# Up projection of the feed-forward blocks by seven products of quarter matrices, with sums of input quarters kept in DRAM

## The chip, the cores and the metric
The kernel runs on one core of one Trainium2 chip. The metric is the device time of one launch in microseconds, the median of several runs. A core has TensorE for matrix products (PE in the profile; PEld is its weight load), VectorE (DVE), ScalarE (ACT), GpSimd (POOL), and SyncE (SP), whose queue starts most transfers here. ACT can start transfers too.

## The reference
Two layers of a decoder over 1056 tokens (1024 of a prompt, 32 of eight samples), all in float32. The part that matters here is the feed-forward of each layer:

```python
hf = jnp.einsum('btd,df->btf', rmsnorm(x, nf_pre), w_up)      # 1024 -> 4096
f  = jnp.einsum('btf,fd->btd', jnp.square(jax.nn.relu(hf)), w_down)   # 4096 -> 1024
x  = x + rmsnorm(f, nf_post)
```

## The kernel before
**Number format.** Every operand of a large product is kept as two fp32r tensors, a rounded high part and the rest as low part: `hh`, `hl` for the normed input (128 partitions x 8 x 1056), `hidh`, `hidl` for the hidden rows, and the slots `wh[:, 0:2]`, `wl[:, 0:2]` and the extra slot `cw` for weights of 128x1024. One product is three matmuls: high times high, high times low, low times high.

**Blocks.** The 4096 hidden columns are cut into 8 blocks of 512. Each block has an up part (`ups`) and a down part. In a Python loop over the two layers, block 0 stands alone, blocks 1 to 6 are a hardware loop on every engine (`Fori`), and block 7 (`ups`, `down_first`, `down`) ends the layer.

- *Up part:* four weight tiles; each is applied to all 1056 tokens in three groups of 352, over 8 slices of the inner dimension (`dense`, matmuls of line 1991). DVE takes each result with relu and the scale `rinv` (line 1747), ACT squares it (1176) and rounds it to `hidh` (1180), DVE makes `hidl` (1766).
- *Down part of blocks 0 to 6:* seven products of quarter matrices instead of eight (`downs`, table `PRODUCTS`, matmuls of line 2487 with 264 columns). The block's weight is cut in quarters `a11`, `a12`, `a21`, `a22`, the hidden tensor in `b11` to `b22`. Each product is four units of 12 matmuls, one for each pair of PSUM banks, in the order `TURN`; DVE takes every unit from PSUM and adds it to the running sum in `z` (`take`, lines 1777 and 1779). Sums of hidden quarters are made by DVE (`less`, 1760) and rounded by ACT (`high_sum`), sums of weight quarters by POOL.
- *Weights:* before a product runs, its weight must be rounded into a free slot and its low part made. POOL does both for most (`split_one`, lines 685 and 687), ACT rounds four of the down weights (`high_down`, 1194) and POOL makes their low part (`low_one`, 701). A slot becomes free (`wfree`) when the product that used it ends, and the other slot covers one product meanwhile.
- *Transfers:* SP loads weights (lines 598, 605) when the semaphore `split` says that the buffer was used up. The residual `x` lies in DRAM as `x_spill` from before the feed-forward to its end.

The order on each engine is written out by hand; engines meet only at semaphores. The instructions of one queue run strictly in order, so a wait holds everything behind it.

## Time and profile before

| | us |
|---|---|
| median of 3 runs | 2558.09 (2558.03 to 2558.55) |
| the profiled execution, its own time | 2556.82 |
| its span in the trace | 2555.0 |
| TensorE busy | 2509.7 (98%) |
| DVE / ACT / POOL busy | 1397.3 / 795.3 / 963.2 |
| mean granted TensorE clock | 0.998 of full speed |
| DRAM read / written | 158.85 / 23.11 MB |

Matmuls overlap in their pipeline, so the duration of one (285 ns with 264 columns) is longer than its share of the time; stage times below are taken from the start of one stage to the start of the next. A released engine is named with what released it; "issue" is a wait for nothing that the profile can name.

### The profile page before, as it was taken

How to read it: one execution, taken by the hardware profiler on the slowest of the kernel's cores; microseconds unless marked ns; L12 is line 12 of the kernel's file. 1: busy time of each engine (PE TensorE's matmuls, PEld its weight loads, DVE VectorE, ACT ScalarE, POOL GpSimd, SP SyncE). 2: the span in 40 equal slices, each digit the busy share in tenths (PEclk: the TensorE clock that was granted, in tenths of full speed). 3: DMA queues.
4: the chain of work that ended last, by engine and by line, in shares of the span. 5: the costliest groups of instructions: out<-in, count | busy, mean ns of one | idle time of the engine just before them, and what ended most of it. 6: DMA issues, size and time to landing. Idle time of an engine off the chain costs nothing.

```text
span 2555.0 us, 45179 instructions
## 1 busy us (share of the span) xinstructions
PE 2509.7 (98%) x17828; PEld 2264.7 (89%) x17828; DVE 1397.3 (55%) x1966; ACT 795.3 (31%) x1281; POOL 963.2 (38%) x443
## 2 busy tenths in 40 slices
PE   8999999999999999999999999999999999999998
PEld 6996666988999999999989866669899999999998
DVE  5546666358346445643664566662684455345526
ACT  3125555234112111211441255551431112112214
POOL 2431000215664565455214300003065655664541
PEclk9999999999999999999999999999999999999999
DMA  6114332221111011010331153323211110111013
GB/s 229 44 38 127 90 88 83 110 83 60 67 50 47 35 52 63 22 61 33 135 118 42 40 135 89 87 67 118 85 51 66 50 66 16 66 49 57 25 42 144
DMA packets 99962, 187.12 MB, mean 73 GB/s; under 512 B 30704, under 2 KB 43184, under 8 KB 99824
## 3 DMA queue, kind: packets, MB, share of 16 engines
q1 hardware_dynamic: 97120, 176.83, 21.2%
q0 software_dynamic: 2560, 8.39, 1.2%
q8 instruction: 93, 1.52, 0.2%
q14 instruction: 45, 0.37, 0.0%
q10 hardware_dynamic: 144, 0.00, 0.0%
HBM read 158.85 MB, written 23.11 MB: 71 GB/s over the span
## 4 chain that ended last, share of the span: by engine, by line
PE 81%; issue 7%; DVE 5%; ACT 3%; POOLq 2%; POOL 1%; DVEq 1%; SPq 1%; DMA 0%; ACTq 0%
PE psum L1991 37%; PE psum L2487 21%; PE psum L2181 3%; PE psum L1976 3%; PE psum L2207 3%; PE psum L2193 2%; PE psum L2084 2%; PE psum L2228 2%; PE psum L2021 1%; ACT z L1010 1%; DVE stat L1569 1%; PE psum L2514 1%; PE psum L2264 1%; PE psum L2241 1%; PE psum L2239 1%
## 5 line engine op out<-in xcount | busy, mean ns | idle before, releaser
L1991 PE MATMUL psum<-hh,wh 128*128 128x352 f32 x2064 | 668.8, 324 | 0.8 <-DVE z L1419 0.8
L1991 PE MATMUL psum<-hh,wl 128*128 128x352 f32 x2064 | 662.8, 321 | 0.0
L1991 PE MATMUL psum<-hl,wh 128*128 128x352 f32 x2064 | 662.7, 321 | 0.0
L685 POOL TENSOR_TENSOR wh<-raw,ones 128x1024 fp32r<-128x1024 f32 x106 | 205.4, 1937 | 539.8 <-PE psum L1991 429.1
L2487 PE MATMUL psum<-hidh,wh 128*128 128x264 f32 x1344 | 384.6, 286 | 7.3 <-issue 4.1
L1991 PEld LDWEIGHTS psum<-hh,wh 128*128 128x128 f32 x2064 | 387.9, 188 | 2.6 <-issue 1.7
L1991 PEld LDWEIGHTS psum<-hl,wh 128*128 128x128 f32 x2064 | 388.5, 188 | 0.8
L1991 PEld LDWEIGHTS psum<-hh,wl 128*128 128x128 f32 x2064 | 387.5, 188 | 0.0
L2487 PE MATMUL psum<-hidl,wh 128*128 128x264 f32 x1344 | 383.7, 285 | 0.0
L2487 PE MATMUL psum<-hidh,wl 128*128 128x264 f32 x1344 | 382.8, 285 | 0.0
L1779 DVE TENSOR_TENSOR z<-psum,z 128x528 f32<-128x528 f32 x360 | 246.0, 702 | 129.4 <-PE psum L2487 129.4
L687 POOL TENSOR_TENSOR wl<-raw,wh 128x1024 fp32r<-128x1024 f32 x106 | 272.7, 2573 | 15.1
L2487 PEld LDWEIGHTS psum<-hidh,wh 128*128 128x128 f32 x1344 | 253.6, 189 | 10.6 <-issue 8.3
L2487 PEld LDWEIGHTS psum<-hidh,wl 128*128 128x128 f32 x1344 | 254.1, 189 | 0.0
L2487 PEld LDWEIGHTS psum<-hidl,wh 128*128 128x128 f32 x1344 | 253.7, 189 | 0.0
L1747 DVE SCALAR_TENSOR_TENSOR z<-psum,rinv 128x1056 f32<-128x1056 f32 x56 | 70.4, 1257 | 323.9 <-PE psum L1991 322.1
L1176 ACT ACTIVATE z<-z 128x1056 f32<-128x1056 f32 x56 | 60.7, 1088 | 583.9 <-DVE stat L1751 575.6
L1766 DVE TENSOR_TENSOR hidl<-z,hidh 128x1056 fp32r<-128x1056 f32 (+1 forms) x126 | 168.2, 1338 | 61.1 <-ACT hidh L1180 58.8
L1180 ACT ACTIVATE hidh<-z 128x1056 fp32r<-128x1056 f32 (+1 forms) x126 | 111.9, 890 | 215.3 <-DVE z L1760 211.9
L758 POOL DMA_INDIRECT z<-cache_k,krows x32 | 31.1, 973 | 375.3 <-DVE cn L1605 371.0
L1760 DVE TENSOR_TENSOR z<-z 128x528 f32<-128x528 f32 (+1 forms) x98 | 134.9, 1378 | 18.3 <-ACT z L1176 15.9
L701 POOL TENSOR_TENSOR wl<-sacc,wh 128x1024 fp32r<-128x1024 f32 x28 | 76.3, 2726 | 134.6 <-ACT wh L1194 134.6
(286 smaller groups left out, 4231.8 us busy)
## 6 DMA issues: line engine op xcount, KB each, us to landing
raw<-wst SPq DMA_DIRECT2D x104, 512.0 KB, 3.4
z<-cache_c SPq DMA_DIRECT2D x352, 64.0 KB, 1.9
x<-x_spill SPq DMA_DIRECT2D x4, 4224.0 KB, 14.5
t<-wst SPq DMA_DIRECT2D x56, 256.0 KB, 4.0
raw<-cache_c SPq DMA_DIRECT2D x160, 64.0 KB, 1.9
x_spill<-x SPq DMA_DIRECT2D x2, 4224.0 KB, 13.8
x_spill<-x SPq DMA_DIRECT2D x6, 1408.0 KB, 5.2
cn<-wst SPq DMA_DIRECT2D x28, 256.0 KB, 3.3
```

The costliest lines, as they stand in the source:

```text
L685: pool.tensor_tensor(wh[:, s, :], src, ones[:, 0:1].to_broadcast([P, TW]), ALU.mult)
L687: pool.tensor_tensor(wl[:, s, :], src, wh[:, s, :].bitcast(F32), ALU.subtract).then_inc(split.sem, 1)
L701: pool.tensor_tensor(wl[:, s, :], src, wh[:, s, :].bitcast(F32), ALU.subtract).then_inc(split.sem, 1)
L1180: act.activation(hid_of(t, hidh)[:, ks, :], src[:, ks, :], ACT.Copy).then_inc(hid_h.sem, 1)
L1760: return dve.tensor_tensor(out[:, ks, :], a[:, ks, :], b[:, ks, :], ALU.subtract)
L1766: dve.tensor_tensor(hid_of(t, hidl)[:, ks, :], src[:, ks, :], hid_of(t, hidh)[:, ks, :].bitcast(F32), ALU.subtract).then_inc(hid_l.sem, 1)
L1779: ins = dve.tensor_tensor(part, dn_banks(u), part, ALU.add)
L1976: ins = pe.matmul(bank3(u, g), w, m[:, k, cols(g)], start=(first and n == 0), stop=(last and n == 2))
L1991: ins = pe.matmul(bank3(u, g), w[:, s, o:o + P], m[:, k, cols(g)], start=(k == 0 and n == 0), stop=(k == kk - 1 and n == 2))
L2181: ins = pe.matmul(ps[2 * e + h][:, 0:w], qs[e][0:KQ, u, tok(j)], keys[0:KQ, 2 * (u % 2) + e, 512 * h:512 * h + w], start=True, stop=not last)
L2207: ins = pe.matmul(ps[6][64 * e:64 * e + 64, 0:P], vals[:, kb, (2 * u + e) * VD:(2 * u + e) * VD + VD], pts[2 * e + kb // 4][:, kb % 4, :], ...
L2487: ins = pe.matmul(psum[:, 2 * u + q, 0:HW], w[:, o:o + P], m[:, t, k * HB + q * HW:k * HB + q * HW + HW], start=(fresh and k == 0 and n == ...
```

## The change
The up part of blocks 1 to 7 of each layer is done by seven products of quarters as well. Let the input be cut in four: inner half (`kh` 0 or 1, 4 slices of 128 each) by token half (`nh` 0 or 1, 528 tokens each).

- **Products.** The table `UPS` names for each product the weight slot, the input quarter, one of two sets of four PSUM banks, and whether the sum starts anew. Each product is two units of 24 matmuls with 264 columns: 336 matmuls in a block instead of 288 with 352 columns.
- **Input sums.** The products with token half 1 need sums of input quarters, `T_1` to `T_4`, and the plain quarter `B_22`. There is room for one version of each in `hh`/`hl` at a time. All five are kept in DRAM (`hq`, high and low part), and ACT loads them over the used quarter: five loads of 2 x 1056 KB in each block, each behind a wait for the product that used the quarter last.
- **Making the sums.** In the down part of block 0 of each layer. SP stores `B_22`, waits for that store, loads four quarters of `x_spill` (into the memory of `hh` and `hl`, token half 1, seen as `x2` and `hl_raw`), ACT scales them by the gain (`gained`), DVE and POOL subtract, SP stores two of the raw results (`tq`), ACT rounds (`high_t`) and DVE makes the low part (`low_t`) of `T_1` and `T_2`; `T_3` and `T_4` follow in the up part of block 1, from the raw results loaded again.
- **Results.** ACT copies three of the products out of PSUM (`copies`), DVE adds the others (`added`), and applies relu and `rinv` (`relu_of`, `last_relu`).
- **Weights.** 12 slot fills in a block (`N_BODY`) instead of 10. ACT rounds all of them; POOL makes the low part of nine, DVE of three (`low_weight`: fills 2, 3 and 5). POOL now makes the sums for the up weights too, but rounds none except `cw`. The up quarters share the buffers of the down quarters (`u11` is `a21`, `u12` is `a12`, the sum `us4` is `a11`).
- `TURN` becomes (0, 3, 2, 1); `down_first` of block 7 takes its inputs by halves in another order.

Core of the diff:

```diff
+UPS = [(2, 0, 1, 1, True), (0, 0, 0, 0, True), (1, 1, 1, 0, False), (0, 0, 1, 1, False),
+       (1, 1, 0, 1, True), (0, 1, 1, 0, False), (1, 0, 1, 0, False)]
...
+        with nc.sbuf_tensor("hl_raw", [P, KD, TOK], F32) as hl_raw:
+            pass
         hl = sb("hl", [P, KD, TOK], F32R)
...
# SP, down part of block 0
+                quarter_in(u22, up1, 1, 1, up_q)
+                splits(1)
+                quarter_in(u21, up1, 1, 0, up_q)
+                sp.wait_ge(hl_new.sem, at.whole(hl_new, KD))
+                keep(B_22, 1, hq3_out)
...
+                sp.wait_ge(hq3_out.sem, at.value(hq3_out))
+                sp.dma_start(part_of(hl_raw, 0, 1), part_of(xs, 0, 0)).then_inc(xa_in.sem, 16)
+                sp.dma_start(part_of(x2, 0, 1), part_of(xs, 0, 1)).then_inc(xa_in.sem, 16)
+                sp.dma_start(part_of(hl_raw, 1, 1), part_of(xs, 1, 1)).then_inc(xb_in.sem, 16)
+                sp.dma_start(part_of(x2, 1, 1), part_of(xs, 1, 0)).then_inc(xb_in.sem, 16)
+                sp.wait_ge(tr_dve.sem, at.value(tr_dve, 2))
+                sp.dma_start(flat(tq[0]), part_of(x2, 0, 1)).then_inc(hq1_out.sem, 16)
...
+                splits(4)
+                quarter_in(u11, up1, 0, 0, up_a11)
+                sp.wait_ge(t_lo.sem, at.value(t_lo, 1))
+                keep(T_1, 0, hq1_out)
+                splits(6)
+                quarter_in(u12, up1, 0, 1, up_a12)
+                sp.wait_ge(tr_pool.sem, at.value(tr_pool, 1))
+                sp.dma_start(flat(tq[1]), part_of(x2, 1, 1)).then_inc(hq3_out.sem, 16)
...
+                sp.wait_ge(t_lo.sem, at.value(t_lo, 2))
+                keep(T_2, 1, hq3_out)
...
# ACT, down part of block 0 (hidden_parts)
                     high_sum(3, two, 0, b12)
+                    gained(hl_raw, 0, 1, 0, xa_in)
+                    gained(x2, 0, 1, 0, xa_in)
                     high_sum(1, both, PH, b11)
                     at.step(s2_new)
                     act.wait_ge(s2_new.sem, at.value(s2_new))
                     high_down(0, 3, a21)
+                    gained(hl_raw, 1, 1, 1, xb_in)
                     high_sum(2, both, 2 * PH, b12)
+                    gained(x2, 1, 1, 1, xb_in)
...
# ACT, first half of the up part (first = block 1)
+                    new_sum(s2_new)
+                    weight(1, u21)
+                    copies(0, 1, 1, 1)
...
+                    load(B_22, 0, hq1_in, 2)
+                    copies(1, 0, 0, 0)
+                    new_sum(s4_new)
+                    weight(2, us4)
+                    copies(2, 0, 0, 1)
+                    if first:
+                        act.wait_ge(hq3_out.sem, at.whole(hq3_out, 80))
+                        load_raw(0, 1, hq3_in, 6)
+                    else:
+                        load(T_3, 1, hq3_in, 6)
...
+                    weight(3, u12)
+                    if first:
+                        load_raw(1, 0, hq1_in, 8)
+                        act.wait_ge(hq3_in.sem, at.value(hq3_in))
+                        high_t(1, 2, None, 0)
+                    else:
+                        load(T_4, 0, hq1_in, 8)
+                    new_sum(s3_new)
+                    weight(4, u21)
```

## Rows read from the trace of the kernel before
**Rows 1.** The page: busy time of each engine; lines of the chain that ended last.
```profile
PE 2509.7 (98%) x17828; PEld 2264.7 (89%) x17828; DVE 1397.3 (55%) x1966; ACT 795.3 (31%) x1281; POOL 963.2 (38%) x443
...
PE psum L1991 37%; PE psum L2487 21%; PE psum L2181 3%; PE psum L1976 3%; PE psum L2207 3%; PE psum L2193 2%; PE psum L2084 2%; PE psum L2228 2%; PE psum L2021 1%; ACT z L1010 1%; DVE stat L1569 1%; PE psum L2514 1%; PE psum L2264 1%; PE psum L2241 1%; PE psum L2239 1%
```
**Rows 2.** Busy time by stretch: one block's up part, its down part, both.
```profile
743.18:788.97 45.79, 45.79 (x290) 45.79 (x290) 14.77 (x15) 6.74 (x7) 28.60 (x13) 1.00 0.14 51
788.97:830.21 41.24, 41.13 (x339) 40.93 (x337) 29.33 (x37) 9.79 (x10) 22.05 (x9) 1.00 0.13 46
743.18:830.21 87.03, 86.92 (x626) 86.72 (x625) 44.10 (x52) 16.52 (x17) 50.64 (x22) 1.00 0.14 49
```
**Rows 3.** Chain in order of time: end of block 0 (both layers), next up part.
```profile
632.43 23.69 PE psum L2487 x192
656.12 45.81 PE psum L1991 x288
...
1897.40 25.16 PE psum L2487 x192
```
**Rows 4.** Groups by shape: matmuls of the up and down parts.
```profile
L1991 PE MATMUL psum<-hh,wh 128*128 128x352 f32 x2064 | 668.8, 324 | 0.8 <-DVE z L1419 0.8
...
L2487 PE MATMUL psum<-hidh,wh 128*128 128x264 f32 x1344 | 384.6, 286 | 7.3 <-issue 4.1 <-DVE z L1777 1.8
```
**Rows 5.** Timeline of POOL in one block: rounding a weight, a sum of quarters.
```profile
743.42 1.89 POOL L685 TENSOR_TENSOR wh<-raw,ones 128x1024 fp32r<-128x1024 f32 x1 [1.45 <-PE psum L1991]
...
747.80 2.39 POOL L710 TENSOR_TENSOR sacc<-sacc,t 128x1024 f32<-128x1024 f32 x1
```
**Rows 6.** Timeline of ACT in one block: a square, a rounded weight.
```profile
756.14 1.09 ACT L1176 ACTIVATE z<-z 128x1056 f32<-128x1056 f32 x1 [23.43 <-DVE stat L1751]
...
801.18 1.06 ACT L1194 ACTIVATE wh<-sacc 128x1024 fp32r<-128x1024 f32 x1
```
**Rows 7.** Timeline of DVE in one block: a quarter sum, a low part.
```profile
715.82 2.90 DVE L1760 TENSOR_TENSOR z<-z 128x528 f32<-128x528 f32 x1
...
721.35 1.26 DVE L1766 TENSOR_TENSOR hidl<-z,hidh 128x1056 fp32r<-128x1056 f32 x1 [0.17 <-issue]
```
**Rows 8.** Timeline of DVE, POOL, ACT and SP in block 0 of layer 1.
```profile
631.63 2.54 DVE L1777 COPY z<-psum 128x528 f32<-128x528 f32 x4
...
595.51 4.21 POOL L710 TENSOR_TENSOR sacc<-sacc,t 128x1024 f32<-128x1024 f32 x1 [67.93 <-DMA t<-wst]
...
628.64 2.50 POOL L701 TENSOR_TENSOR wl<-sacc,wh 128x1024 fp32r<-128x1024 f32 x1 [6.34 <-ACT wh L1194]
...
615.14 1.18 ACT L1180 ACTIVATE hidh<-z 128x528 fp32r<-128x528 f32 x2
...
627.52 1.04 ACT L1194 ACTIVATE wh<-sacc 128x1024 fp32r<-128x1024 f32 x1
...
586.89 0.34 SPq L605 DMA_DIRECT2D t<-wst  x1
...
617.37 0.98 SPq L598 DMA_DIRECT2D raw<-wst  x2
```
**Rows 9.** DMA issues: KB of each, median us from issue to landing.
```profile
x<-x_spill SPq DMA_DIRECT2D x4, 4224.0 KB, 14.5
...
t<-wst SPq DMA_DIRECT2D x56, 256.0 KB, 4.0
```
**Rows 10.** One line's instructions: a transfer issued by ACT, duration in ns.
```profile
L826 ACTq DMA_DIRECT2D gpre<-pre x1: 398/398/398, 0.8 to 0.8; - x1
```
**Rows 11.** Stretches with transfers: last columns are clock, DMA share, GB/s.
```profile
2496.00:2511.00 15.00, 15.00 (x97) 15.00 (x96) 6.28 (x5) 6.26 (x6) 4.42 (x3) 1.00 0.81 324
828.00:832.00 4.00, 4.00 (x32) 4.00 (x31) 1.44 (x3) 0.00 (x0) 2.53 (x2) 1.00 0.87 288
```
**Rows 12.** TensorE in layer 2's block 0: a wait; the stretch behind it with its clock.
```profile
1897.40 0.56 PE L2487 MATMUL psum<-hidh,wh 128*128 128x264 f32 x1 [2.06 <-issue]
...
1898.00:1900.00 2.00, 2.00 (x11) 0.50 0.01 4
```

More of the change, by code:

```diff
@@ L67 @@
 PH = 4
-HIDS = 9
+HIDS, HIDS_BODY = 9, 7
+UPS = [(2, 0, 1, 1, True), (0, 0, 0, 0, True), (1, 1, 1, 0, False), (0, 0, 1, 1, False),
+       (1, 1, 0, 1, True), (0, 1, 1, 0, False), (1, 0, 1, 0, False)]
+UH = 2 * len(UPS)
+T_1, T_2, B_22, T_3, T_4 = range(5)
 G_MIX_PRE, G_MIX_POST, G_FFN_PRE, G_FFN_POST, G_Q, G_C, G_V, NGAIN = 0, 8, 16, 24, 32, 34, 35, 39
@@ L223, in build @@
         s4 = raw[:, 0, :]
+        u11, u12, u21, u22, us4 = a21, a12, raw[:, 0, :], raw[:, 1, :], a11
         b11, b12 = z[:, 8:10, 0:HB], z[:, 8:10, HB:TOK]
@@ L622, in _, with quarter_in @@
-                for t in range(8):
-                    up_in(base + 8 * SB + t, t, (-5, -6)[t] if t < 2 else t - 1)
-                at.step(split, 8)
+                def quarter_in(dst, tile, row, col, done, after=None):
+                    src = [wst[l, tile + (2 * row + e)] for e in range(2)]
+                    if after is not None:
+                        splits(after)
+                    for e in range(2):
+                        sp.dma_start(dst[:, TW // 2 * e:TW // 2 * e + TW // 2],
+                                     src[e][:, TW // 2 * col:TW // 2 * col + TW // 2]).then_inc(done.sem, 16)
@@ L1237, in _, with gained @@
-                hidden()
+                    at.step(dn_a11, 32)
+                    at.step(wfree, N_DN + 1)
+                    high_t(1, 0, hq3_out, 48)
+                def gained(src, kh, nh, gains_at, loaded):
+                    act.wait_ge(loaded.sem, at.whole(loaded, 32))
+                    for k in range(4):
+                        part = src[:, 4 * kh + k, HB * nh:HB * nh + HB]
+                        ins = act.activation(part, part, ACT.Copy,
+                                             scale=gn[:, G_FFN_PRE + gains_at * 4 + k:G_FFN_PRE + gains_at * 4 + k + 1])
+                    ins.then_inc(xq_new.sem, 1)
@@ new lines, in high_t, with load @@
+                def high_t(kh, n, stored, so_far):
+                    if stored is not None:
+                        act.wait_ge(stored.sem, at.whole(stored, so_far))
+                    act.activation(part_of(hh, kh, 1), part_of(hl_raw, kh, 1), ACT.Copy).then_inc(t_hi.sem, 1)
+                def load(t, kh, done, free):
+                    act.wait_ge(up_full.sem, at.value(up_full, free))
+                    for n, m in enumerate((hh, hl)):
+                        act.dma_start(part_of(m, kh, 1).bitcast(F32), flat(hq[t, n])).then_inc(done.sem, 16)
+                    at.step(done, 32)
@@ new lines, in load_raw, with copies @@
+                def load_raw(t, kh, done, free):
+                    act.wait_ge(up_full.sem, at.value(up_full, free))
+                    act.dma_start(part_of(hl_raw, kh, 1), flat(tq[t])).then_inc(done.sem, 16)
+                    at.step(done, 16)
+                def copies(f, st, row, half):
+                    for u in range(2):
+                        act.wait_ge(up_full.sem, at.value(up_full, 2 * f + u + 1))
+                        act.activation(quarter(8 + 2 * row + u, half), up_banks(st, u), ACT.Copy).then_inc(up_act.sem, 1)
@@ L1238, in _ @@
+                first_half(False)
+                last_hid(0, 1, b12)
+                weight(5, u22)
+                for row, half, part in ((0, 0, b11), (1, 1, b22), (1, 0, b21)):
+                    square_of(part)
+                    last_hid(row, half, part)
+                at.step(up_full, UH)
                 act.wait_ge(fsq_free.sem, at.value(fsq_free))
@@ L1854, in block_of @@
-                    low(3)
-                    for m in range(UNITS_DOWN if not last else 4):
-                        if last and m == 2 and l < DEPTH - 1:
+                    low_weight(2, us4)
+                    low_weight(3, u12)
+                    for u in range(2):
+                        added(3, 1, 0, 1, u)
+                    relu_of(b12, 1)
+                    for u in range(2):
+                        added(4, 1, 0, 0, u)
+                    relu_of(b11, 0)
+                    low_weight(5, u22)
@@ new lines, in block_of @@
+                    at.step(dn_hi, 5)
+                    added(5, 0, 1, 1, 0)
+                    low(0, 1, b12)
+                    added(5, 0, 1, 1, 1)
+                    relu_of(b22, 1)
+                    low(0, 0, b11)
+                    last_relu(0)
+                    last_relu(1)
+                    at.step(up_full, UH)
+                    at.step(up_act, 6)
+                    low(1, 1, b22)
+                    low(1, 0, b21)
+                    for m in range(4):
+                        if m == 2 and l < DEPTH - 1:
```

597 lines of the change are left out of this document (429 added, 168 removed).

## The prediction
> **What bounds the kernel.** The page comes first: TensorE is busy 98% of the span, and the up and down matmuls alone hold 58% of the chain [rows 1]. Then the chain in order of time: from 656.12 on, the up part of a block takes 45.8 us without a gap, and the down part follows at once [rows 3]. The busy times of one block say the same: TensorE 86.9 of 87.0 us, DVE 44, ACT 17, POOL 51 [rows 2]. So in the steady blocks only matmul time counts, and the other engines have half their time free. Block 0 is different: what the chain shows last there are waits for weights and for DVE, and in the change this is where new work is put.
>
> **What it removes.** Both parts now have the same form. A down part is 336 matmuls with 264 columns (7 products x 4 units x 12) and takes 41.24 us; an up part is 288 matmuls with 352 columns and takes 45.79 us [rows 2, 4]. That is 122.7 and 159 ns for each; an up part of 7 x 2 x 24 = 336 matmuls of 264 columns must also take 41.24. Gain: 4.55 us for each of 14 blocks, **63.7 us**. Nothing else that is removed lies on the path.
>
> **Steady blocks (2 to 7 of each layer, 12 up parts).** A product takes 5.89 us. I follow every gate with t = 0 at the start of the up part, so products start at 0, 5.9, 11.8, 17.7, 23.6, 29.5, 35.3 and the down part at 41.2.
> - *Load of the engines:* ACT gets 12 weights x 1.06, 4 squares and 7 roundings x 1.09, 6 copies of about 0.6 (two of 528 elements took 1.18) and 10 issues x 0.40: about 32 us of 82.5 [rows 6, 8, 10]. POOL gets 9 low parts, 8 sums and twice the rounding of `cw`: 19 x 2.4 + 2 x 1.9 = 49, a gain of nothing and a loss of nothing against 51 [rows 2, 5]. DVE gets 34 units x 0.64 (four took 2.54) and some 20 instructions on SBUF of 1.26: about 47 [rows 7, 8]. None becomes the bound by its sum.
> - *Weights:* a slot is free at the end of product n-2, and product n starts 5.9 later. ACT 1.06, POOL 2.5, semaphores 0.3: 3.9, slack 2.0 [rows 6, 8]. Beside a working DVE a POOL instruction took up to 4.21 [rows 8]; that would leave 0.3. The fills that are made from a sum made just before (the fourth of the down part) have 1.2, as now.
> - *The fourth product (start of sum st1, t = 23.6)* has the tightest DVE path. At 17.7 ACT copies (0.8), issues two transfers (0.8), rounds `u12` (1.06): 20.5. DVE's low part takes 1.2, then `added` 0.7, and it must be done by 23.5: slack 1.0. POOL's sum of down quarters starts when `a11` has landed, 4 us after 15.1 [rows 9], so it runs about 19 to 21.5. The row of 2.90 us for a sum of 528 elements, where one of 1056 elements takes 1.26, shows that DVE can wait out a POOL instruction when both work on SBUF [rows 7]. Then the slack is gone, no more. Bounds for this: 0 and 2.4 us a block (a whole POOL instruction, [rows 5]); I take 0.25, near the lower end, since the slack covers the case that I worked out.
> - *Input sums:* the transfer of a residual of 4.33 MB took 14.5 us [rows 9]. The stretch with such a transfer shows 324 GB/s at a share of 0.81, the one with rows of 2 KB 288 at 0.87 [rows 11]; at full share that is 400 and 331. With 2112-byte rows I take 370 and 2 us of latency, as the trace has no such transfer. `B_22` (2.16 MB, wanted at 17.7) is issued at 6.8: lands at 14.7. `T_3`, issued at 18.5 behind `a11` and beside `a12`: 27.7, wanted at 29.5. `T_4`, issued at 24: 18.5 + 2 + 4.85 MB / 370 = 33.6, wanted at 35.3. `T_1`, `T_2` have 40 us. All hidden, with 1.7 us left for `T_4`.
>
> Sum for steady blocks: 12 x 0.25 = **3 us** (0 to 29).
>
> **Block 0.** Now its third product ends at 632.4, when DVE has taken the first unit of it and `wh` was rounded at 627.5 [rows 3, 8]. In the change ACT may round that weight only after two calls of `gained` on residual quarters, and these stand at the end of a row of transfers on SP:
> 1. The low part of the sum `s4` frees `raw` at 617.4, where SP goes on [rows 8]. POOL waited from the first issue at 586.9 to 595.5 for eight loads; it now waits for four of them and can start 3 us earlier: 614.
> 2. SP then issues `u21` and the store of `B_22`, 2.7 MB: lands at 614 + 2 + 7.2 = 623.3.
> 3. Only then it issues the residual quarters. Half of 4.33 MB: 623.5 + 2 + 6.5 = 632.
> 4. ACT: 8 activations of 528 elements x 0.59 = 4.8, rounding of the hidden sum 1.1: 638.
> 5. DVE: low part 1.25, `less` 1.3 to 2.9, first unit 0.7: 642.7. ACT and POOL have the weight at 641.8.
>
> The fourth product starts at 642.7 and not at 632.4: 10.3 us. Of `raw_t` (2112 elements, 2.3 us, twice between units) and of the fourth weight, which stands behind 4.8 us more of `gained`, I charge 1.5. Block 0: 12 us (bounds: 8, at 400 GB/s and 1 us of latency in steps 2 and 3; 17, at 331 and with DVE and POOL holding each other once more).
>
> Wait of this length costs once more. In layer 2 TensorE waited 2.06 us, and in the stretch behind it the granted clock was 0.50, the lower level of 1.2 GHz; the same 192 matmuls took 25.2 instead of 23.7 us [rows 3, 12]. So a wait that ends at a slow clock costs 1.5 us more. In both layers the weights behind it come later than the units by about that much, so I take 0.5 of it, in the 12.
>
> **Block 1.** T = 0 at its start. `T_1` and `u12` go out as one stretch of 2.7 MB, then the raw result `tq[1]`, then ACT rounds `T_2` (2.0), DVE makes its low part (2.3): about 10 us after the start, wanted at 11.8. At about the same moment SP issues the store of `T_2` (2.16 MB) and two weight quarters (1.05 MB), and ACT the load of `B_22` (2.16 MB), which is wanted at 17.7. Issued alone at 11 it would land at 19; with an equal share of the engines each has half the rate: 11 + 2 + 11.7 = 24.5. **6 to 7 us** of wait at the fourth product. It repeats in small: ACT waits for the store of `T_2` before it may load the raw result, then rounds `T_3` before it rounds the fourth weight, and POOL's sums wait for quarters that stood behind the stores: sixth product +1.5 to 3.4. In the down part of block 1 ACT waits for the store of `T_4`, and the seventh weight and then POOL's sums slip: 1.5. Block 1: 11 us (bounds 3: the engines serve the load first and only the small waits stay; 17: reads and writes hinder each other).
>
> On equal shares the Trainium skill has a rule: in "DMA: Bandwidth & Descriptors", section "Issuing engines are not separate DMA queues", transfers started by ACT, SP and POOL run on the same 16 engines and interleave. By it the load meets the store as computed; separate queues would take some 5 us off each layer. No stretch of this trace has two queues with large transfers.
>
> **Rest.** In block 7 `down_first` has 36 matmuls of 352 columns, 5.7 us, before it needs the last hidden quarter; last relu 0.9, square 1.1, rounding 1.1, low part 1.25 and semaphores make 4.7. Nothing. Layer ends, attention and input part are as before.
>
> **Sum.** -63.7 + 2 x (12 + 11) + 3 = -14.7. The profiled execution took 2556.82 (span 2555.0); 2542 by its own time. The median of the runs stands 1.3 above it: **2543.4 us**, -0.6%.
>
> **Rivals.** What a measurement of this kernel can tell from no change is 0.2%, 5 us.
> - *A, the starts are hidden better (17%).* Transfers run at 400 GB/s, the load of `B_22` is served before the store, and DVE, ACT, POOL keep in step: 8 + 3 us a layer. 2558.1 - 63.7 + 22 + 1 = 2517. For it: block 0 has slack on every engine but ACT. Against: step 3 waits for step 2 whatever the rate is.
> - *B, the gain is eaten by small waits in every block (13%).* DVE meets a POOL instruction at the fourth product and at `low`, `last_relu` before the down part: 1 to 1.5 us x 12. For it: the row of 2.90; against: both have a place where POOL idles. -14.7 + 10 to 15: 2554 to 2558.
> - *C, slower, `T_4` late in every steady block (17%).* It is wanted at 35.3; it is late by 20.5 + 4.85 MB / rate - 35.3. At the 288 GB/s of the one stretch that is 2.0 us, x 12 = 24 us, and the starts grow by some 5: 2572. It decides from about 1.7 us (294 GB/s) on. Against: at share 0.87 those queues were not full.
> - *D, forecast (53%).* 2530 to 2552.
>
> **Range and chances.** D's own range is 2530 to 2552. With A and C: 2517 to 2568 holds 8 in 10. Faster by over 0.2% (below 2553): A, most of D and a third of B, 0.69. Within: 0.13. Slower: C and the tail of D, 0.18.
>
> **What the profile after would show.** Up stretches of the steady blocks of 41.2 to 41.7 us, L1991 left with 264-column groups in their place, one block every 82.5. A wait of some 10 us in block 0 of each layer at its fourth product, released by DVE or POOL, with ACT before it waiting for a transfer from `x_spill`; then a stretch at clock 0.5. A wait of about 6 us in block 1, 17.7 us into it, ended by the load of `hh`/`hl`. In steady blocks no wait over 0.5. The forecast is wrong if a steady block takes 84 us or more (B, C), if DMA share in block 1 stays at one queue's level while the load lands early (A), or if block 0 to 1 take over 17 us more each, as the queues are in order and one late store holds SP, ACT and then POOL.

## The result: slower by 2.5%, and the profile after
The changed kernel takes **2623.06 us** (median of 4 runs, 2616.68 to 2624.32), the kernel before 2558.32 (4 runs): ratio 1.0246, 95% interval 1.0229 to 1.0264. 2543.4 was forecast, so the forecast is 80 us too low, and the time lies 55 us above its range. The profiled execution has a span of 2621.5 us, 66.5 above that of before.

The page of the changed kernel: busy time of each engine, the chain's shares by engine, the costliest group of matmuls, and the landing of the loads of input quarters.
```profile
PE 2476.4 (94%) x18500; PEld 2220.4 (85%) x18500; DVE 1564.5 (60%) x2018; ACT 981.8 (37%) x1489; POOL 1028.0 (39%) x435
...
PE 64%; issue 9%; DVE 8%; POOLq 6%; ACT 4%; DMA 4%; POOL 2%; DVEq 1%; ACTq 1%; SPq 1%
...
L2913 PE MATMUL psum<-hidh,wh 128*128 128x264 f32 x1344 | 395.4, 294 | 69.5 <-POOL wl L798 30.7
...
hh<-h_quarters ACTq DMA_DIRECT2D x62, 1056.0 KB, 5.9
hl<-h_quarters ACTq DMA_DIRECT2D x62, 1056.0 KB, 8.5
```
TensorE is busy 33 us less than before [rows 1], and yet the span grew. Most waits stand at `L2913`, the matmuls of the *down* part, in which the change touched only the order `TURN` and the orders of the engines that feed it. Its idle time was 7.3 us for this group before [rows 4] and is 69.5 now; the new up part (`L2870`) has 24.6, all in block 1.

Busy time by stretch, layer 1, block 4: its up part, its down part, both. [Rows 2] are the same stretches of before.
```profile
952.53:993.26 40.73, 40.73 (x338) 40.73 (x338) 17.30 (x17) 16.14 (x18) 22.14 (x10) 1.00 0.71 253
993.26:1039.71 46.45, 42.91 (x338) 42.50 (x338) 33.62 (x38) 11.25 (x11) 31.56 (x12) 0.96 0.28 101
952.53:1039.71 87.18, 83.64 (x674) 83.23 (x674) 50.92 (x54) 27.40 (x29) 53.71 (x22) 0.98 0.48 172
```
The up part went from 45.79 to 40.73 us without a gap, 0.5 better than forecast. The down part went from 41.24 to 46.45. What one part wins the next gives back. The ten steady blocks that can be read this way (2 to 6 of each layer) take 85.8 to 87.6 us, 86.7 on average.

The chain in order of time, for four rows of this block: end of a down part, up part, POOL's sum in the down part, the rest of that part.
```profile
927.61 24.92 PE psum L2913 x192
952.53 40.73 PE psum L2870 x336
...
999.75 3.51 POOLq L814
...
1014.59 25.12 PE psum L2913 x192
```
Which engine it waits for stands in the list of TensorE's waits: us in total, times, longest.
```profile
PE psum L2913 <- POOL wl L798: 30.7, 12, 3.4
PE psum L2870 <- POOL wl L798: 23.6, 4, 8.6
PE psum L2913 <- issue: 22.2, 6, 8.1
```
The first row is the down parts of blocks 1 to 6 (12 waits of up to 3.4 us); the second is block 1, two waits in each layer; the longest of the third is block 0's fourth product.

**Where in the steady down part.** The timeline of ACT, DVE and POOL around the wait that ends at 1014.59:
```profile
996.61 1.07 ACT L1324 ACTIVATE hidh<-z 128x1056 fp32r<-128x1056 f32 x1
1009.90 1.10 ACT L1324 ACTIVATE hidh<-z 128x1056 fp32r<-128x1056 f32 x1 [12.22 <-DVE z L2078]
1010.90 1.04 ACT L1338 ACTIVATE wh<-sacc 128x1024 fp32r<-128x1024 f32 x1
...
1001.18 3.19 DVE L2084 TENSOR_TENSOR hidl<-z,hidh 128x1056 fp32r<-128x1056 f32 x1 [0.17 <-issue]
1004.30 2.54 DVE L2097 TENSOR_TENSOR z<-psum,z 128x528 f32<-128x528 f32 x4
1006.76 4.20 DVE L2078 TENSOR_TENSOR z<-z 128x1056 f32<-128x1056 f32 x2
...
999.78 3.48 POOL L813 TENSOR_TENSOR raw<-raw 128x1024 f32<-128x1024 f32 x1 [1.40 <-DMA raw<-wst]
1003.47 2.66 POOL L817 TENSOR_TENSOR cw<-raw,ones 128x1024 fp32r<-128x1024 f32 x1 [0.21 <-issue]
1006.27 2.40 POOL L819 TENSOR_TENSOR cw<-raw,cw 128x1024 fp32r<-128x1024 f32 x1
1012.02 2.35 POOL L798 TENSOR_TENSOR wl<-sacc,wh 128x1024 fp32r<-128x1024 f32 x1 [3.34 <-ACT wh L1338]
```
Read it backwards. TensorE waits for POOL's low part of the eighth weight (1012.02). POOL waited 3.34 us for ACT, which rounds that weight at 1010.90. ACT sat idle for 12.22 us, with the weight's sum ready, because a rounding of the hidden sum `b11` stands ahead of it in ACT's queue. That sum was waiting for DVE (`less`, 1006.76), and DVE makes it only after all four units of the second down product (1004.30). So three queues in order made one late sum into a late weight.

The rows show a second thing on the same path. DVE's low part at 1001.18 took 3.19 us and the first of the two sums at 1006.76 took 3.03 (the row holds both), where the same instructions take 1.25 elsewhere in this trace; both began while a step of POOL's sum for the next up part was running, and both ended 1.1 us after the POOL instruction beside them. By an estimate from these durations DVE lost 3.7 us here, about as much as the whole wait. Order and this meeting of DVE and POOL act together.

That also makes two kinds of steady blocks. In five of the ten POOL's sum waits 1.4 to 2.8 us for its weight quarter; DVE's two sums then take 4.2 us or more, and TensorE has one wait of 3.0 to 3.4 us. In the other five POOL's sum waits 0.3 to 0.9 us and the two sums take 2.4; TensorE then waits three times, in block 5 1.13 us for DVE's unit (the row), 1.60 for POOL's low part and 0.93 for DVE again, and no slow clock follows:
```profile
1093.26 0.39 PE L2913 MATMUL psum<-hidh,wh 128*128 128x264 f32 x1 [1.13 <-DVE z L2097]
```
Down parts of the first kind take 46.3 to 46.9 us, those of the second 45.1 to 45.7.

**Block 0.** SP's load of the residual, ACT's scaling, and the fourth product's first matmul:
```profile
626.40 0.39 SPq L678 DMA_DIRECT2D hl_raw<-x_spill  x1
...
634.37 2.62 ACT L1387 ACTIVATE hl_raw<-hl_raw,gn 128x528 f32<-128x528 f32 x4 [2.08 <-DMA x<-x_spill]
...
645.26 0.56 PE L2913 MATMUL psum<-hidh,wh 128*128 128x264 f32 x1 [7.56 <-issue]
```
**Block 1.** From 674.64 to 730.75, 56.1 us for an up part that takes 40.7. First its stretch, then the three waits in it (2.67, 1.01, 8.59 us), then what stood before the last of them on ACT, DVE and POOL.
```profile
674.64:730.75 56.11, 43.84 (x337) 43.24 (x336) 28.65 (x19) 20.39 (x21) 34.20 (x12) 0.91 0.79 280
```
```profile
689.13 0.39 PE L2870 MATMUL psum<-hh,wh 128*128 128x264 f32 x1 [2.67 <-POOL wl L798]
702.00 0.36 PE L2870 MATMUL psum<-hh,wh 128*128 128x264 f32 x1 [1.01 <-DVE z L2194]
716.67 0.59 PE L2870 MATMUL psum<-hh,wh 128*128 128x264 f32 x1 [8.59 <-POOL wl L798]
...
706.57 1.97 ACT L1395 ACTIVATE hh<-hl_raw 128x2112 fp32r<-128x2112 f32 x1 [6.59 <-DMA hl_raw<-t_quarters]
708.44 1.04 ACT L1338 ACTIVATE wh<-raw 128x1024 fp32r<-128x1024 f32 x1
...
700.78 2.69 POOL L813 TENSOR_TENSOR sacc<-sacc,t 128x1024 f32<-128x1024 f32 x1 [9.15 <-DMA sacc<-wst]
...
709.03 4.27 POOL L827 TENSOR_TENSOR sacc<-sacc,t 128x1024 f32<-128x1024 f32 x1 [0.16 <-issue]
713.46 3.15 POOL L798 TENSOR_TENSOR wl<-raw,wh 128x1024 fp32r<-128x1024 f32 x1 [0.16 <-issue]
```
The long wait is at the sixth product. Its weight was rounded at 708.4; POOL then still had a sum of down quarters to finish, as a weight quarter had landed 9.15 us after POOL began to wait for it.

**The account**, from the starts of the up parts in the two chains, measured from the same earlier stage:

| per layer, change against before | forecast | measured, layer 1 / 2 |
|---|---|---|
| to the start of block 2 (blocks 0 and 1) | +18.5 | +33.2 / +37.8 |
| block 2 to block 7, five blocks | -21.5 | -1.5 / -2.2 |
| block 7 | -4.3 | -2.4 / -2.5 |

The rest of the 66.5, 4 us, lies ahead of and between these stages.

### The profile page after: what moved, and what is told of

It is laid out like the page before. It is cut to its first block, busy times and chain, and to the rows that moved or that the text cites. A ratio compares the mean times of both kernels' runs of the same rounds, so it can differ in the third digit from the quotient of the medians.

```text
span 2621.5 us, 47149 instructions
## 1 busy us (share of the span) xinstructions
PE 2476.4 (94%) x18500; PEld 2220.4 (85%) x18500; DVE 1564.5 (60%) x2018; ACT 981.8 (37%) x1489; POOL 1028.0 (39%) x435
## 4 chain that ended last, share of the span: by engine, by line
PE 64%; issue 9%; DVE 8%; POOLq 6%; ACT 4%; DMA 4%; POOL 2%; DVEq 1%; ACTq 1%; SPq 1%
PE psum L2870 18%; PE psum L2913 12%; PE psum L2378 11%; PE psum L2568 3%; PE psum L2363 3%; PE psum L2594 3%; DMA h_quarters<-hl 2%; PE psum L2580 2%; PE psum L2471 2%; PE psum L2615 2%; POOLq L821 2%; POOLq L814 2%; POOLq L818 1%; PE psum L2408 1%; POOL wl L798 1%
## 5 line engine op out<-in xcount | busy, mean ns | idle before, releaser
L2913 PE MATMUL psum<-hidh,wh 128*128 128x264 f32 x1344 | 395.4, 294 | 69.5 <-POOL wl L798 30.7
L2870 PE MATMUL psum<-hh,wh 128*128 128x264 f32 x1344 | 384.9, 286 | 24.6 <-POOL wl L798 23.6
L2913 PE MATMUL psum<-hidl,wh 128*128 128x264 f32 x1344 | 391.1, 291 | 0.0
L2913 PE MATMUL psum<-hidh,wl 128*128 128x264 f32 x1344 | 390.2, 290 | 0.0
L2870 PE MATMUL psum<-hh,wl 128*128 128x264 f32 x1344 | 383.6, 285 | 0.0
L2870 PE MATMUL psum<-hl,wh 128*128 128x264 f32 x1344 | 383.4, 285 | 0.0
L2913 PEld LDWEIGHTS psum<-hidh,wh 128*128 128x128 f32 x1344 | 261.9, 195 | 77.5 <-issue 56.9
L2870 PEld LDWEIGHTS psum<-hh,wh 128*128 128x128 f32 x1344 | 255.4, 190 | 25.7 <-POOL wl L798 24.5
L2913 PEld LDWEIGHTS psum<-hidl,wh 128*128 128x128 f32 x1344 | 262.2, 195 | 0.0
L2913 PEld LDWEIGHTS psum<-hidh,wl 128*128 128x128 f32 x1344 | 262.0, 195 | 0.0
L2870 PEld LDWEIGHTS psum<-hl,wh 128*128 128x128 f32 x1344 | 255.5, 190 | 0.0
L2870 PEld LDWEIGHTS psum<-hh,wl 128*128 128x128 f32 x1344 | 255.4, 190 | 0.0
L2378 PE MATMUL psum<-hh,wh 128*128 128x352 f32 x720 | 235.1, 326 | 6.9 <-DVE wl L1693 3.3
L2378 PE MATMUL psum<-hh,wl 128*128 128x352 f32 x720 | 231.1, 321 | 0.0
L2378 PE MATMUL psum<-hl,wh 128*128 128x352 f32 x720 | 230.9, 321 | 0.0
L798 POOL TENSOR_TENSOR wl<-raw,wh 128x1024 fp32r<-128x1024 f32 x40 | 104.8, 2620 | 189.8 <-ACT wh L1338 189.5
```

Of the source, the lines that this page charges most:

```text
L798: pool.tensor_tensor(wl[:, s, :], src, wh[:, s, :].bitcast(F32), ALU.subtract).then_inc(split.sem, 1)
L2378: ins = pe.matmul(bank3(u, g), w[:, s, o:o + P], m[:, k, cols(g)], start=(k == 0 and n == 0), stop=(k == kk - 1 and n == 2))
L2870: ins = pe.matmul(psum[:, up_bank(st, u) + q, 0:HW], w[:, o:o + P], m[:, 4 * kh + k, nh * HB + q * HW:nh * HB + q * HW + HW], start=(fresh ...
L2913: ins = pe.matmul(psum[:, 2 * u + q, 0:HW], w[:, o:o + P], m[:, t, k * HB + q * HW:k * HB + q * HW + HW], start=(fresh and k == 0 and n == ...
```

## Experiments
Unless a diff says otherwise, each starts from the changed kernel. Ratios are against the kernel before, run on the same chip; the experiments ran on several chips, so small differences are to be read by the ratios. Kernels with the changed one's block 0 as it is reach block 1 of layer 1 after 139.8 to 143.6 us, counted from a fixed matmul of an earlier stage: differences of 3 us there say nothing.

**weight8_first.** ACT rounds the eighth weight ahead of the hidden sum.
```diff
-                    high_sum(1, both, PH, b11)
                     new_sum(s2_new)
                     weight(8, a21)
+                    high_sum(1, both, PH, b11)
```


> Only ACT's order in the body: the eighth weight is rounded before the third hidden sum. Theory ORDER: in each of the 12 down parts of blocks 1 to 6 TensorE waits about 3.5 us at its fourth product, because the eighth weight stands behind a hidden sum on ACT that DVE makes only after all four units of the second product; 1.6 us of slow clock follow. With the weight first, the wait falls to what the third product's unit on DVE leaves, some 0.5 us, and the slow clock goes: down parts of 46.0 become 42 us, the whole 2623 - 12 x 4 = 2575. Rival TRANSFERS: the five loads a block and DVE and POOL on the same memory stretch the down part; then no order helps, within 5 us of 2623.


Measured: 2605.96 us, ratio 1.0194 (1.0173 to 1.0216). 17 us gained; steady blocks take 84.1 to 84.9 us, the first of each layer 86.5.

**less_early.** The other end of the same dependency: DVE makes the sum ahead of the second product's units.
```diff
                         low(0, both, b11)
                         dve.drain()
-                        low(3, both, b12)
-                        take(1, TURN)
                         less(b11, b12, b11, both).then_inc(h_sum.sem, 1)
+                        take(1, TURN[:2])
+                        low(3, both, b12)
+                        take(1, TURN[2:])
```


> Only DVE's order in the body: the sum of hidden quarters that the eighth weight indirectly waits for is made right after the low part of b11, before the units of the second product, and the low part of the fourth hidden row goes between those units. ORDER: ACT gets its sum about 6 us earlier, the eighth weight is then gated by its free slot alone; the waits at the third, fourth and fifth product go too: down parts of 41.5 to 42, the whole 2567 to 2577. TRANSFERS: no change.


Measured: 2601.44 us, 1.0164 (1.0147 to 1.0181); steady blocks take about 84.0 (83.7 to 85.7). Waits of TensorE in this kernel (its down part is L2914):
```profile
PE psum L2914 <- DVE z L2097: 15.7, 22, 1.9
PE psum L2914 <- POOL wl L798: 5.7, 4, 1.8
```
The waits for POOL's low part fell from 30.7 to 5.7 us. The direction is right, but the gain is only 22 us. What comes next are waits for DVE's units (first row; 11.8 us before this edit): in block 4 DVE's low part and sum still take 2.89 and 2.77 us beside POOL's sum, where 1.25 is their time alone.

**both_orders.** Both edits.


> Both edits. ORDER: not the sum of the two, since they remove the same wait: 2565 to 2575. TRANSFERS: no change. If they did remove two different waits, 2540.


Measured: 2604.52 us, 1.0169 (1.0152 to 1.0186): together no better than either. One row of the waits:
```profile
PE psum L2914 <- POOL wl L798: 16.6, 8, 4.9
```
ACT is no longer late, and in part of the blocks POOL is. In its queue a sum of up quarters (`sum_1(u21, u22)`) stands ahead of the eighth weight's low part; in block 2 that sum waits 3.10 us for its quarter, and TensorE then 2.89 for the low part. Over the ten steady blocks the waits for POOL's low part add up to 8.9 us and those for DVE's units to 9.9; the longest of the row, 4.9, is in block 1.

**less_and_pool_late.** DVE's early sum, and POOL's sum moved behind the low parts of three weights, one step between each.
```diff
                     low_one(1, a11)
-                    sum_1(u21, u22, up_q, dn_full, PH)
                     low_one(0, a21)
                     sum_3(a21, a22)
                     low_one(1, a21)
+                    ups_sum = sum_1_steps(u21, u22, up_q, dn_full, PH)
+                    next(ups_sum)
                     low_one(0, a22)
+                    next(ups_sum)
+                    low_one(1, a12)
+                    next(ups_sum)
                     next_ups()
-                    low_one(1, a12)
...
```


> In the body: DVE's early sum as in less_early, and on POOL the three steps of the sum for the next up part go behind the low parts of the eighth, ninth and tenth weight instead of ahead of the eighth. ORDER, second part: with DVE's order mended (84.0 us a block) the rest stands on POOL, where the eighth weight's low part waits for a sum whose quarter lands late behind the loads of input sums: blocks of 82.6 to 83.2, the whole 2601 - 12 x 1 = 2589. Rival: POOL is not what is left, DVE's units are; 2598 to 2604.


Measured: **2570.15 us**, 1.0033 (1.002 to 1.0045), 53 us below the changed kernel and 19 better than expected. The shortest of its blocks, its up and its down part:
```profile
2382.08:2463.80 81.72, 81.72 (x675) 81.72 (x674) 48.62 (x54) 27.59 (x29) 52.67 (x21) 1.00 0.52 184
```
TensorE is busy for all 81.72 us, at full clock. The ten steady blocks take 81.7 to 83.4 us, 82.4 on average, against 87.03 [rows 2]: 4.6 us gained, as the forecast's 4.55. Every down part takes 41.02 without a wait. So the place of these DVE and POOL instructions is the steady blocks' part of the miss. The edit does two things at once, and no run parts them: nothing stands ahead of the low part, and POOL's sum no longer runs beside DVE's low part and sum, which take 1.25 us each again. POOL's edit without DVE's was not run. What is left are waits in the up part: for DVE before the fifth product in two blocks (up to 0.85 us) and, in six of the ten, of 0.2 to 1.0 us before the sixth for a load of an input quarter.

**before_late_sum.** The test the other way: in the kernel *before*, DVE's last hidden sum is put behind all four units of the second product, as the change has it.


> The kernel before, with one edit in the blocks' body: DVE makes the last sum of b11 behind all four units of the second down product and not behind two. ORDER: also without the new up part this delays the hidden sum on ACT and the weight behind it. The units end 2.9 us later and the weight had 1.2 to 2 us of slack: 1 to 1.5 us of wait a block, maybe a slow clock: 2559 + 12 x 1.3 = 2575. If the sum's place does nothing by itself, 2559.


Measured: 2584.15 us, 1.0092 (1.0075 to 1.0109). Its blocks take 88.99 us against 87.03, each with one wait for DVE:
```profile
PE psum L2490 <- DVE z L1779: 18.7, 12, 1.6
```
The same move costs 2 us a block there, where the changed kernel has lost over 4. The wait is also another one. TensorE goes on at 902.89 when DVE has taken the third product's first unit; the eighth weight's low part was ready at 901.57. DVE was late since its next sum had taken 2.90 us beside POOL's low part. So the place of the sum costs by itself, but this run does not show the path over the weight.

**loads_small.** Each load of an input quarter moves 8 of 528 columns; the sums of input quarters that the products use are then not the right ones.


> Left out: each of the five loads of a block brings 8 columns of 528; every wait and all full stores stay. ORDER: steady blocks don't change (86.7 us), block 1 loses the collision of one load with the store of T_2, 5 us a layer: 2610 to 2615. Rival TRANSFERS: the loads slow DVE, ACT or POOL or the weights' transfers in steady blocks: down parts get shorter by over 1 us each, below 2600.


Measured: 2609.32 us, 1.0193 (1.0176 to 1.021). Steady blocks take 85.5 us, 1.2 less; block 1's up part takes 55.9, as with whole loads. So traffic of the loads costs 1 us a block. In block 3 the weight quarter of POOL's sum now lands in time (the sum waited 1.37 us for it with whole loads), and DVE's two sums take 2.41 us and not 4.19. And these loads are not what block 1 waits for; its two loads of raw results were whole in this run.

**stores_small.** The stores of `T_1` to `T_4` move 8 columns, and the loads read `B_22` in their place (wrong sums again).


> Left out: the stores of T_1 to T_4 write 8 columns of 528, and the loads read B_22 in their place (full size); every wait stays. COLLISION and CHAIN: the load of B_22 in block 1 meets no store and lands in 8 and not 13 us, ACT waits no longer for the stores of T_2 and T_4: block 1 gets 12 to 15 us shorter in each layer, steady blocks stay: 2593 to 2599. Rival: the stores are hidden and block 1 waits for ACT, DVE and POOL steps: 2615 or more.


Measured: 2605.72 us, 1.0194 (1.0171 to 1.0218). Block 1's up part falls from 56.1 to 47.4 us; steady blocks are unchanged. The one wait left in it:
```profile
711.70 0.42 PE L2872 MATMUL psum<-hh,wh 128*128 128x264 f32 x1 [5.06 <-POOL wl L800]
```
In layer 2 the up part falls from 57.1 to 46.7. Less traffic and shorter waits of ACT and SP for a store come together here; the run does not part them.

**b22_store_early.** SP stores `B_22` ahead of the loads of `u22` and `u21`.


> Only SP's order in block 0: the store of B_22 goes out before the two weight quarters that wait for POOL, 16 us earlier, so the loads of the residual quarters wait only for the end of the up part (about 619 instead of 626). Theory CHAIN: the 11 us wait at block 0's fourth product hangs on these loads: it shrinks by 7 us and everything behind it moves with it: 2623 - 2 x 7 = 2609. Rival DVE: the wait hangs on DVE and POOL holding each other up, and nothing changes by more than 2 us.


Measured: 2619.23 us, 1.0229 (1.0205 to 1.0253), a gain of 4 and not of 14, and not clear of noise: the two kernels' runs overlap, and block 1 of layer 1 begins 1.0 us later than in the changed kernel. The residual's load was issued at 618.9 and not at 626.4, yet ACT scaled it only at 632.9, as it waited for DVE with another instruction ahead.

**gained_later.** In addition ACT rounds the fourth and fifth product's weights ahead of the calls of `gained`.


> The early store of B_22, and ACT in block 0 rounds the fourth and fifth weight before it scales the residual quarters. Theory CHAIN (one serial chain of stores, loads and their small steps runs through blocks 0 and 1 and sets when block 2 starts): the wait at block 0's fourth product goes from 11 us to about 4, but the steps of the input sums end no sooner, and block 1 waits the longer: the whole stays within 5 us of 2619. Rival LOCAL (each wait costs only what stands before it on its own engine): block 0 gets 7 us a layer shorter and nothing is given back: 2605.


Measured: 2614.14 us, 1.0221 (1.0204 to 1.0238). Block 1 begins 6.5 us earlier in layer 1 than in b22_store_early (5.5 than in the changed kernel), and little of it is left in the whole.

**pool_waits.** In block 0 POOL waits for all four quarters before its first sum, as before.


> POOL waits in block 0 for all four down quarters before its first sum, as the kernel before did. Theory PORT (DVE and POOL hold each other when both work on SBUF): POOL's first sum then starts behind DVE's low parts of the input, which take 1.25 us each again and not 2.0, and TensorE's wait of 3 us for a weight's low part in block 0's up part goes: 5 us sooner at the start of the down part; of it 0 to 5 us a layer stay in the end, 2613 to 2623. Rival: POOL is 2 us later and the whole 2 to 4 us slower.


Measured: 2631.27 us, 1.0277 (1.026 to 1.0294). 8 us worse. DVE's five low parts of the input take 6.2 us again and not 10.0, as POOL's sum no longer runs beside them, but the later POOL costs more than that gives.

**block1_order.** In block 1 ACT rounds its next weights ahead of each wait for a store or a raw load.


> ACT's order in block 1 alone: the third and fourth weight are rounded ahead of the waits for the stored T_2 and the loaded raw result, the sixth and seventh ahead of the waits for the stored T_3 and T_4. If ACT's in-order waits hold the weights up: block 1's up part 56 to 50 or 51 us (the sixth product still needs T_3, 5 us late), its down part 47 to 45; 2623 - 2 x 7 = 2609. If the chain of stores and loads itself is what ends last, within 4 us of 2623.


Measured: 2622.06 us, 1.0236 (1.0219 to 1.0253), no change; block 1's up part takes 56.5.

**all_orders.** less_and_pool_late, b22_store_early, gained_later and block1_order in one kernel.


> All edits of order together: early store of B_22, residual quarters scaled later, block 1's order, DVE's early sum, POOL's late sum. The sum of what they gave or should give alone: 2623 - 9 (start) - 14 (block 1) - 34 (steady) = 2566; if block 1 gives back what the others gain, 2580.


Measured: 2556.16 us (10 runs, 2551.08 to 2562.45), 0.9986 (0.9974 to 0.9998). The blocks from 2 to 6 take 81.7 to 83.5; the wait at the sixth product of block 1 stays:
```profile
711.53 0.59 PE L2894 MATMUL psum<-hh,wh 128*128 128x264 f32 x1 [9.56 <-POOL wl L798]
```

**all_but_block1.** all_orders without block1_order.


> The kernel with all orders mended, but with ACT's order in block 1 as the change has it. Theory 'the order in block 1 gives nothing, as it gave nothing alone': 2554 to 2558, the same as with it. Rival 'it counts once block 1 is entered earlier, as the weights are then ready before the sums': 2560 to 2566.


Measured: 2561.16 us (10 runs, 2555.51 to 2566.89), 1.0008 (0.9997 to 1.0019). 5 us more than all_orders, but on another chip, and the intervals just overlap: inconclusive.

**all_orders_small.** all_orders with stores_small (wrong sums).


> The kernel with all orders mended, and in it the stores of T_1 to T_4 cut to 8 of 528 columns, their loads reading B_22 (part of the computation is left out: the sums of input quarters used are wrong ones). Theory 'the order of three instructions in the steady blocks and the chain of stores and loads in block 1 make up the miss between them': the two gains add, block 1 begins where it did (196 us after the reference point), its up part takes 41 to 44 us, and the time is 2556 - 2 x 9 to 12 = 2532 to 2540. Rival 'the chain of block 1 is held by DVE and POOL and not by the transfers once the orders are mended': 2550 to 2556, with the wait of some 9 us for a low part of POOL still in the up part of block 1.


Measured: 2541.13 us (2538.08 to 2549.41), 0.9935 (0.9912 to 0.9959). 15 us less than all_orders, where 18 to 24 was expected for the two to add. Of the 9.56 us wait 5.9 is left:
```profile
704.93 0.59 PE L2896 MATMUL psum<-hh,wh 128*128 128x264 f32 x1 [5.89 <-POOL wl L800]
```
So the stores are a part of block 1's cost; the wait that is left is again one for POOL.

**all_and_low_first.** all_orders, and in block 1 POOL makes the sixth product's low part ahead of one sum of down quarters.
```diff
+                    if first:
+                        low_one(0, u21)
                     sum_2(a21, a11, dn_a11)
-                    low_one(0, u21)
+                    if not first:
+                        low_one(0, u21)
```


> The kernel with all orders mended, and in block 1 POOL makes the low part of the sixth product's weight ahead of its sum of down quarters. Theory 'of the 9.6 us wait in block 1 one POOL instruction of 4.35 us is only a matter of order': the wait falls to 4.5 to 6 us in layer 1 and by as much in layer 2, and the kernel takes 8 to 10 us less than all_orders on the same chip, 2546 to 2549. Rival 'DVE's low part of the stored sum, 4.5 us beside POOL, is as late': the wait stays above 8 us, no change (within 3 us).


**all_orders_again** was the comparison on the same chip.


> The same kernel as all_orders, for the comparison on the same chip: 2551 to 2562, median near 2556.


Measured: 2557.20 us (0.999, 0.9977 to 1.0003) and 2557.45 (0.9994, 0.9985 to 1.0002), 12 runs each: no difference. Yet the wait did shrink as the first theory has it, from 9.56 to 5.01 us; two rows of the new kernel's TensorE show where it went:
```profile
710.07 0.59 PE L2897 MATMUL psum<-hh,wh 128*128 128x264 f32 x1 [5.01 <-POOL wl L798]
...
719.70 0.48 PE L2897 MATMUL psum<-hh,wh 128*128 128x264 f32 x1 [2.26 <-DVE z L2221]
```
The next product now waits for DVE, which stood behind a 4.55 us low part. Block 1's up part takes 55.8 and 57.3 us in the two layers, against 56.7 and 55.9 in all_orders and 54.6 and 56.1 in its repetition. Both theories were half right: the order held POOL, and behind it DVE is late too.

## Why the prediction was wrong, step by step
- **What bounds the kernel** held for the kernel before. Carried over to the change it did not: there matmul time is 81.7 of a steady block's 86.7 us.
- **What it removes** held, and was a little small: 40.7 us for 336 matmuls of 264 columns, where 41.24 was taken from a down part; that has 0.1 us of waits in it, and even the mended kernel's, without a wait, take 41.0. The gain of the up part is 5.1 us; with the orders mended a whole block gains 4.6 on average (less_and_pool_late), and there it shows in the whole time.
- **Steady blocks, weights: this step failed.** It says that weights have a slack of 2.0 us, for a sum made just before, "the fourth of the down part", 1.2, "as now", and charges nothing for them; the 0.25 us of a steady block is for the fourth product's DVE path. It gated each weight by its slot and its quarter only. On ACT the eighth weight stands behind the rounding of `b11`. It did so before, too:
```profile
800.01 1.09 ACT L1180 ACTIVATE hidh<-z 128x1056 fp32r<-128x1056 f32 x1 [3.31 <-DVE z L1760]
801.18 1.06 ACT L1194 ACTIVATE wh<-sacc 128x1024 fp32r<-128x1024 f32 x1
```
  But there DVE made the sum behind two units of the second product and now behind all four. And on POOL a sum that waits for a transfer now stands ahead of the low part and runs beside DVE's instructions; before there was none. "As now" did not hold in either place, and the diff of DVE's and POOL's down part shows both. Measured: a steady block takes 86.7 us where 82.7 was forecast. Against the 41.0 of the mended kernel its down part loses 4.1 to 5.9 us: in five of ten blocks one wait of 3.0 to 3.4 us and the slow clock behind it, in the others three waits of 3.3 to 4.0 together. Over the blocks from 2 on that is about 43 of the 80 us. That the place of these instructions makes it is shown by less_and_pool_late; how much is their order and how much DVE and POOL holding each other is not.
- **The fourth product's DVE path** (t = 23.6, the fifth in this document's count), where the step looked for trouble, had none in the changed kernel: no wait in the up part of any steady block. In the mended one it has up to 0.85 us in two of ten blocks, of the size of the 0.25 charged.
- **Input sums** held: every load of the steady blocks is hidden, `T_4` too. loads_small shows that they still cost 1.2 us a block by delaying weight quarters that a queue then waits for; with the orders mended `T_3`'s load comes last by 0.2 to 1.0 us in six of ten blocks. Rival C, `T_4` late in every block, is excluded.
- **Block 0** held in mechanism and nearly in size at the fourth product, which starts at 645.3; 642.7 was forecast, which is 644.2 here, as this trace runs 1.5 us behind that of before ahead of the block. The chain ahead of it is the forecast's, link by link (issue of the residual's loads at 626.4, forecast 623.5; last scaling before 637). That wait is 11.3 us against before, 10.3 forecast. But block 1 began 17.0 us late in layer 1 and 19.6 in layer 2, where 12 was the term: in layer 1 the stretch behind the wait took 29.4 us and not 23.7, two more waits of 0.4 and 2.5 us and the rest the slow clock, where 2 us were charged. Step 4's cause was not the transfer alone: b22_store_early issued the residual's loads 7.5 us earlier, and its fourth product started only 2.3 earlier, since ACT's queue had a DVE wait ahead of it.
- **The slow clock behind a wait** held. The first two rows are the end of block 0's wait and the stretch behind it, at 0.50, the lower level of 1.2 GHz. The last two are the wait of a steady block of the first kind and what follows it:
```profile
642.00:646.00 4.00, 0.74 (x3) 0.77 (x4) 4.00 (x4) 3.35 (x6) 3.84 (x2) 0.50 0.00 0
646.00:650.00 4.00, 4.00 (x20) 4.00 (x19) 3.91 (x4) 4.00 (x6) 1.58 (x2) 0.50 0.01 4
...
1011.09:1014.59 3.50, 0.13 (x2) 0.01 (x1) 3.50 (x5) 1.82 (x2) 2.41 (x2) 1.00 0.00 0
1014.59:1018.59 4.00, 4.00 (x23) 4.00 (x24) 1.60 (x2) 0.75 (x1) 3.14 (x1) 0.67 0.00 0
```
  What the forecast missed is that the wait of 3.0 to 3.4 us in five of ten steady blocks costs this too: the 192 matmuls behind it take 24.9 to 26.4 us, not the 23.69 of [rows 3], at least 1.2 us a block. In the other five, behind a wait of 1.6 us, the clock stayed at 1.00.
- **Block 1: the place was wrong, the size too small.** Forecast was a wait of 6 to 7 us at the fourth product for the load of `B_22` beside the store of `T_2`. There was none, and loads_small brought none of it back: the load went out 8.1 us after the block's start (682.7), not 11, and had landed at 691.4, while SP issued the store only at 686.9. Instead the third product waited 2.7, the fifth 1.0 and the sixth 8.6 us, and the sixth was in the forecast with 1.5 to 3.4 (in layer 2 the third waited 4.6 and the sixth 7.8). Up part and down part of block 1 together cost 21 us (layer 1) and 23 (layer 2) over the forecast's 82.5, not 11. Its cause is divided: stores_small takes 8.7 and 10.3 us off the up part, so the stores are near half of it. The rest is waits for POOL and DVE, which exchange the wait when one of them is mended (all_and_low_first); what holds these two in the end is argued from the timelines and not shown.
- On queues that run side by side, the rule of the Trainium skill in "DMA: Bandwidth & Descriptors", section "Issuing engines are not separate DMA queues", agrees with what the trace shows: from 685 to 705 SP's queue (q1 of the profile) moved 3.86 MB and ACT's (q10) 3.51, and their packets took 52% and 49% of the 16 engines' time. Two weight quarters of 256 KB that SP issued at 690.4 and 691.7, behind its own store, landed after 8.7 us (median), where the median of all is 3.3.
- **Rivals.** B had the sign of the steady blocks right and named a mechanism that has a part in the miss, DVE meeting a POOL instruction; its place (the up part) and its size (1 to 1.5 us) were wrong. None named an in-order wait in the down part, though the last sentence of the prediction names the mechanism for blocks 0 and 1: a late store holds SP, ACT and then POOL.

What stays open: how the steady blocks' loss divides between order and the meeting of DVE and POOL (POOL's sum moved alone would be the next run), whether block 1 can be had for less than 50 us with both queues rewritten, and whether block1_order is worth anything. The best kernel measured, all_orders, gives 0.9986 and 0.9994 on two chips; the second interval contains 1, so it is not shown to beat the kernel before.

## What to carry to other kernels
When a diff reorders instructions on several in-order engines, follow each weight backwards through every queue on its way, not only through its buffer: for each instruction ask what stands ahead of it and what that waits for. Ask also what it runs beside: an instruction's time alone is not its time beside the other engine. A part whose matmuls the change leaves alone is the first to check, since its slack was made by an order that the change may have touched. A gain that is spread over many blocks dies of one late instruction a block, and mending one queue shows the next: DVE's edit gave 22 us, with POOL's behind it 53.

## What the runs showed of the hardware
- DVE and POOL hold each other up on SBUF. The same DVE low part of 128x1056 took 1.25 us at 999.76, begun just ahead of POOL's sum, and 3.19 at 1001.18. POOL's sum ran from 999.78 to 1003.26, and the low part ended at 1004.37, 1.1 us later: as if it had stood still until POOL was done. POOL's sum of 128x1024 took from 2.4 to 4.3 us. The Trainium skill ("SBUF — State Buffer", section "Who interferes with whom") says that the two share a pair of ports of which the later engine is locked out for a whole instruction; the trace agrees, with these 1.1 us. In block 1 it is seen on both: DVE's low part of 128x2112 took 2.36 us where it began first (684.52) and 4.49 behind a POOL instruction (714.34), POOL's sum 4.27 beside DVE (709.03).
- Two transfers of 1056 KB with 2112-byte rows that ACT issues take 0.53 and 0.65 us of its queue, not the 0.40 taken from [rows 10]; the longest of the 124 takes 1.45.
- A wait of 3.4 us was followed by 4 us at a mean granted clock of 0.67 (0.50 to 0.67 in five blocks), one of 1.6 us by 4 us at 1.00 (five blocks).
- 336 matmuls of 264 columns can run in 40.7 us, 121 ns each; 122.7 was taken from [rows 2].
- Runs of the mended kernels spread more than those of before: on one chip 2550.1 to 2570.1 (all_and_low_first) and 2554.4 to 2564.4 us (all_orders_again) against 2557.0 to 2563.3.
